# Norm tiles turned without their factors, and the factors applied in place per group and chunk

## Chip, cores and metric

One Trainium2 chip, all 8 cores, one program on each. A core has TensorE (matmuls, transposes), VectorE, ScalarE, GpSimd and SyncE, each with an instruction queue of its own, executed in order; semaphores order them among each other. Each core computes half of one of four samples: 2048 tokens of its own and 3 tiles of 128 tokens of the neighbour's half as far as it needs them. The metric is the device time of the slowest core in microseconds.

## What is computed

A layer of a diffusion backbone, `D` = 1024, for 4 samples of 4096 tokens with 256 context tokens each:

```python
mod = c_act @ w_mod + b_mod                       # six vectors of D per sample
sh1, sc1, gt1, sh2, sc2, gt2 = split(mod, 6)
h  = rms_norm(x, g1) * (1 + sc1) + sh1            # hc: the same for ctx, with its own vectors
q, k, v, a, g = split(h @ w_in, [512, 1024, 1536, 2048])
y_na = neighbourhood attention(q, k, v, hc's k and v)      # 8 heads, 8 x 16 window
y_cv = silu(layer_norm(depthwise_conv31(a * sigmoid(g))))
x  = x + gt1 * (concat(y_na, y_cv) @ w_out)
h2 = rms_norm(x, g2) * (1 + sc2) + sh2
x  = x + gt2 * conv_ffn(h2)                       # up, width-3 conv, silu gate, down
out = rms_norm(x, g_final)
```

## The kernel before

A planner, `schedule()`, writes one list of steps, `ORDER`. Every engine walks this list and does its part of each step, so an engine's order is the list's. There is no other scheduling: an eviction listed behind a long chain of VectorE comes after it.

**Front (0 to 295 us).** 19 tiles of 128 tokens in five groups (`GROUPS`: 4, 4, 4, 4 and 3 tiles) and two context tiles as a sixth. Of group 4 only one tile needs queries and GLU (`nq_of`: 128 columns). For a tile: `xload` (SyncE loads x into one of two buffers, waiting until the tile two ahead was normed), `norm` (ScalarE squares and sums, GpSimd makes the root, VectorE scales into one of two `xn`), `turn` (TensorE transposes 8 blocks of 128 x 128 into PSUM bank 3; VectorE multiplies by `A1` = g1 (1 + sc1) on the way to `hT` at line 875 and adds `SH1` in place at line 878). `A1` and `SH1` come from steps `modS` (128 small matmuls on `wmS`, the first 2048 columns of `w_mod`, loaded first) and `modA`. Then a group is projected: `k`, `q` (four steps each), `u` (GLU, four steps of two units: gate and value), `v` (a step for each tile). A unit is 8 matmuls. Its result lies in one of three PSUM banks in turn; k and u's value are evicted by VectorE, q, v and the gate (tanh) by ScalarE, and a unit waits for the eviction three units back. `hT` has two buffers. The turns of the next group are spread between the steps of a group (`prep`, every `every` steps).

**Conv and LayerNorm chains.** The GLU output is convolved in five blocks of 410 tokens. When the last GLU step of the block's last group is placed, a list `conv` gets: two `uload` steps (16 small DMAs), `conv` for four channel groups (32 matmuls each, banks 4 to 7), `convs` (sums on TensorE, then five VectorE instructions from `mean`, line 913), three `convr` (Newton rounds, nine VectorE instructions, lines 931 to 935), four `convt` (two VectorE instructions each, lines 945 and 948, then SiLU on ScalarE). After each projection step `pops` entries are taken from this list: one, and at the end two or three. The first score matmul waits for the context projections and so for all of VectorE's chain.

**Weights.** GpSimd issues, before anything else, the transfers (with a cast to bf16) of `wmS` in two parts and of `win` in the order keys, queries, GLU, values (line 1056). SyncE issues the x tiles, seven small tables at `modA` and the gate biases `gt1b`, `gt2b` (512 KB each) at step `w4`. Step `w4` also spreads the conv taps on VectorE (line 846).

**Second norm (456 to 534 us).** Per tile: `op` (output projection, 16 matmuls; VectorE adds x, line 997), `n2a` (ScalarE: square, root), `n2b` (VectorE reciprocal, ScalarE scales), `n2c` (TensorE transposes; VectorE multiplies by `A2` from PSUM into `h2T`, line 1008, and adds `SH2`, line 1011). Three steps `dscale` (line 1017) scale down weights on VectorE at tiles 9 to 11. `up` starts when all tiles are through. `h2T` has a column for the token before, so its tiles begin one element into a row.

## Time and profile before

| | us |
|---|---|
| median of 3 runs | 1024.41 (1023.17 to 1025.01) |
| span of the profiled execution, core 2, the slowest | 1017.5 |
| spans of the eight cores | 1010.5 to 1017.5 |
| weights of the factors landed, first projection, first scores | 40.4, 54.6, 294.5 |
| last output projection ended, up projection started | 525.9, 534.1 |

The profile records one execution. Its span reaches from the first to the last instruction of a core; the time of a run also holds what lies around it (6.9 us from this span to the median). PE is TensorE, DVE is VectorE, ACT ScalarE, POOL GpSimd, SP SyncE; a q behind a name is that engine's queue. L875 is line 875 of the kernel. In a timeline row the brackets hold how long the engine sat idle before the row's first instruction, and what released it.

### The profile page before, as it was taken

The numbers are of one execution on the slowest core, as the hardware profiler recorded it, in microseconds if no ns is written. First come the engines' busy times: TensorE is split into PE (matmuls) and PEld (weight loads), VectorE is DVE, ScalarE is ACT, GpSimd is POOL, SyncE is SP. The second block draws the span as 40 slices with busy tenths as digits, with TensorE's granted clock in tenths as the row PEclk, the third lists the DMA queues.
The fourth block names the chain that finished last, engine by engine and source line by source line (L and its number), as shares of the span: only waits on it lengthen the run. The fifth ranks groups of instructions, "written<-read, shape, count | busy, mean of one in ns | idle before, by whom it ended". The sixth has DMA issues, their size and how long they took to land.

```text
span 1017.5 us, 20025 instructions; the slowest of 8 cores (1010.5 to 1017.5 us)
## 1 busy us (share of the span) xinstructions
PE 880.8 (87%) x6820; PEld 497.8 (49%) x6820; DVE 704.6 (69%) x1092; ACT 537.4 (53%) x861; POOL 358.5 (35%) x399
## 2 busy tenths in 40 slices
PE   0289999898758877689979999999999999999993
PEld 0234444345337766664545545555555555555541
DVE  4355575666576888463997877976866866876786
ACT  1022333424558868575566555555555655555663
POOL 3012023022021212100005555665655646554773
PEclk9999999999878989799999999999999999999997
DMA  8996144252268636903413308034007008000224
GB/s 166 166 207 172 53 113 92 64 113 57 77 126 126 80 49 85 135 7 137 128 63 58 58 1 125 1 46 80 1 10 116 1 1 126 1 1 1 83 83 166
DMA packets 57029, 80.77 MB, mean 79 GB/s; under 512 B 4449, under 2 KB 41569, under 8 KB 56930
## 3 DMA queue, kind: packets, MB, share of 16 engines
q0 software_dynamic: 40512, 41.75, 27.8%
q1 hardware_dynamic: 16418, 37.73, 12.3%
q8 instruction: 58, 0.95, 0.4%
q14 instruction: 41, 0.34, 0.1%
HBM read 99.38 MB, written 8.39 MB: 106 GB/s over the span
## 4 chain that ended last, share of the span: by engine, by line
PE 66%; DVE 12%; ACT 7%; issue 7%; DMA 6%; POOL 1%; DVEq 0%; ACTq 0%; another core or an unknown queue 0%; POOLq 0%
PE psbig L681 13%; PE psbig L688 13%; PE psbig L702 13%; PE psbig L492 12%; ACT sb_pT L764 4%; DMA sb_wmS<-w_mod 4%; PE psbig L649 3%; PE psbig L575 3%; PE psbig L607 3%; DMA sb_wm<-w_mod 2%; PE psbig L620 2%; DVE sb_xm L1035 1%; DVE sb_gl L1023 1%; PE psbig L531 1%; DVE sb_xm L997 1%
## 5 line engine op out<-in xcount | busy, mean ns | idle before, releaser
L1111 POOL TENSOR_TENSOR sb_vl<-sb_vl,sb_v 128x410 f32<-128x410 f32 (+1 forms) x110 | 120.9, 1099 | 271.9 <-DVE sb_vl L1029 271.9
L702 PE MATMUL psbig<-sb_wdn,sb_hid 128*128 128x512 bf16 x704 | 166.6, 381 | 10.2 <-POOL sb_hid L1118 8.8
L681 PE MATMUL psbig<-sb_h2T,sb_wupg 128*128 128x412 bf16 (+1 forms) x880 | 172.5, 339 | 0.7 <-DVE sb_gl L1026 0.7
L688 PE MATMUL psbig<-sb_h2T,sb_wupv 128*128 128x412 bf16 (+1 forms) x880 | 171.4, 338 | 0.0
L492 PE MATMUL psbig<-sb_hT,sb_win 128*128 128x512 bf16 (+3 forms) x672 | 133.9, 353 | 12.0 <-DVE sb_hT L878 3.6
L1118 POOL TENSOR_TENSOR sb_hid<-sb_sl,sb_vl 128x410 bf16<-128x410 f32 (+1 forms) x110 | 133.0, 1209 | 23.1 <-POOL sb_vl L1111 22.8
L764 ACT ACTIVATE sb_pT<-psbig 128x896 bf16<-128x896 f32 (+1 forms) x136 | 118.2, 903 | 38.3 <-PE psbig L607 32.6
L799 ACT ACTIVATE sb_gl<-psbig,sb_fcb,sb_fcw 128x410 f32<-128x410 f32 (+1 forms) x110 | 75.8, 689 | 102.0 <-PE psbig L681 101.9
L681 PEld LDWEIGHTS psbig<-sb_h2T,sb_wupg 128*128 128x128 bf16 x880 | 86.2, 98 | 75.2 <-issue 2.9
L1035 DVE TENSOR_TENSOR sb_xm<-psbig,sb_xm 128x1024 f32<-128x1024 f32 x96 | 116.0, 1215 | 5.9 <-PE psbig L702 5.9
L688 PEld LDWEIGHTS psbig<-sb_h2T,sb_wupv 128*128 128x128 bf16 x880 | 86.1, 98 | 67.6 <-issue 0.7
L1023 DVE SCALAR_TENSOR_TENSOR sb_gl<-psbig,sb_fcw,sb_gl 128x410 f32<-128x410 f32 (+1 forms) x110 | 70.7, 643 | 61.4 <-ACT sb_gl L799 61.4
L702 PEld LDWEIGHTS psbig<-sb_wdn,sb_hid 128*128 128x128 bf16 x704 | 68.8, 98 | 89.2 <-issue 14.8
L803 ACT ACTIVATE sb_vl<-psbig,sb_fcb,sb_fcw 128x410 f32<-128x410 f32 (+1 forms) x110 | 76.0, 690 | 64.1 <-PE psbig L688 38.2
L492 PEld LDWEIGHTS psbig<-sb_hT,sb_win 128*128 128x128 bf16 x672 | 60.6, 98 | 78.8 <-issue 23.6
L1029 DVE SCALAR_TENSOR_TENSOR sb_vl<-psbig,sb_fcw,sb_vl 128x410 f32<-128x410 f32 (+1 forms) x110 | 70.6, 642 | 36.8 <-ACT sb_v L805 36.8
L1026 DVE SCALAR_TENSOR_TENSOR sb_gl<-psbig,sb_fcw,sb_gl 128x410 f32<-128x410 f32 (+1 forms) x110 | 70.9, 645 | 11.4
L962 DVE TENSOR_TENSOR sb_pT<-sb_pT,sb_Etab 128x640 bf16<-128x640 bf16 (+3 forms) x152 | 63.7, 444 | 14.9 <-ACT sb_pT L764 13.4
L807 ACT ACTIVATE sb_sl<-sb_gl 128x410 f32<-128x410 f32 (+1 forms) x110 | 59.8, 543 | 16.5 <-DVE sb_gl L1026 16.5
L1065 POOL TENSOR_SCALAR sb_rst<-sb_ssq 128x1 f32<-128x1 f32 x21 | 9.5, 452 | 162.9 <-ACT sb_xn L718 161.9
L805 ACT ACTIVATE sb_v<-psbig,sb_fcw 128x410 f32<-128x410 f32 (+1 forms) x110 | 65.4, 594 | 0.0
L649 PE MATMUL psbig<-sb_wout,sb_yT 128*128 128x512 bf16 x256 | 57.5, 379 | 0.9 <-DVE sb_xh L990 0.9
(133 smaller groups left out, 1165.7 us busy)
## 6 DMA issues: line engine op xcount, KB each, us to landing
sb_xt<-x SPq DMA_DIRECT2D x19, 512.0 KB, 5.2
sb_wm<-w_mod POOLq DMA_DIRECT2D x16, 512.0 KB, 6.2
sb_xr<-x SPq DMA_DIRECT2D x16, 512.0 KB, 3.7
out<-sb_xm SPq DMA_DIRECT2D x16, 512.0 KB, 2.7
sb_wupg<-w_up POOLq DMA_DIRECT2D x4, 1024.0 KB, 11.8
sb_wupv<-w_up POOLq DMA_DIRECT2D x4, 1024.0 KB, 17.4
sb_wdn<-w_down POOLq DMA_DIRECT2D x4, 1024.0 KB, 21.4
sb_bst<-btab SPq DMA_DIRECT2D x8, 448.0 KB, 5.6
```

What stands on the lines that cost most here:

```text
L492: mm = T.matmul(ps[:, 0:n], lhs(kc), rhs(kc), start=(kc == 0), stop=(kc == 7))
L649: mm = T.matmul(PS[b0 + half][:, :], yT[:, kc, t * 128:(t + 1) * 128], wout[:, kc, half * 512:(half + 1) * 512], start=(kc == 0), stop=(kc ...
L681: mm = T.matmul(PS[bg][:, 0:no + 2], wupg[s][:, kc, i * 128:(i + 1) * 128], h2T[:, kc, o0:o0 + no + 2], start=(kc == 0), stop=(kc == 7))
L688: mm = T.matmul(PS[bg + 1][:, 0:no + 2], wupv[s][:, kc, i * 128:(i + 1) * 128], h2T[:, kc, o0:o0 + no + 2], start=(kc == 0), stop=(kc == 7))
L702: mm = T.matmul(PS[b0 + half][:, :], hid[:, i, t * 128:(t + 1) * 128], wdn[s][:, i, half * 512:(half + 1) * 512], start=(i == 0), stop=(i ...
L764: A.activation(pT[n % 4][:, 0:w // 128, :].rearrange("p a b -> p (a b)"), PSBIG[:, b0 * 512:b0 * 512 + w], AF.Exp).then_inc(a_ex, 1)
L799: A.activation(gl[k][:, 0:no], PS[2 * k][:, 1:1 + no], AF.Identity, bias=fcb[:, j:j + 1], scale=fcw[:, j, 1:2]).then_inc(a_gl, 1)
L803: A.activation(vl[k][:, 0:no], PS[2 * k + 1][:, 1:1 + no], AF.Identity, bias=fcb[:, NFC + j:NFC + j + 1], scale=fcw[:, NFC + j, 1:2]).then ...
L1023: V.scalar_tensor_tensor(gl[k][:, 0:no], PS[2 * k][:, 0:no], fcw[:, j, 0:1], gl[k][:, 0:no], ALU.mult, ALU.add).then_inc(v_g1, 1)
L1035: V.tensor_tensor(xm[:, t, :], PSBIG[:, b0:b0 + 1024], xm[:, t, :], ALU.add).then_inc(v_dn, 1)
L1111: G.tensor_tensor(vl[k][:, 0:no], vl[k][:, 0:no], v2[k][:, 0:no], ALU.add).then_inc(g_va, 1)
L1118: G.tensor_tensor(hid[:, i, o0:o0 + no], sl[k][:, 0:no], vl[k][:, 0:no], ALU.mult).then_inc(g_hid, 1)
```

## The change

Four things. (1) `turn` only copies a transposed tile from PSUM to `hT`; a new step `hmod` scales and shifts the whole group in place, one instruction for each of the 8 channel chunks with the factors as per-partition scalars, and TensorE waits chunk by chunk. `modS` and `modA` move behind the four turns of group 0. (2) The same in the second norm: `n2c` copies, `h2mod` scales four tiles in 8 instructions. (3) `win` is loaded as keys, queries, values, GLU. (4) The order of the front is written out in `PARTS`: group 0's GLU comes after group 1's keys; a GLU step takes two entries of the `conv` list; the table step `w4` moves up to group 0's last key step.

```diff
+PARTS = [
+    [("k", 0), ("q", 0), ("v", 0), ("next", 1)],
+    [("k", 1), ("u", 0)],
+    [("u", 1), ("q", 1), ("v", 1), ("next", 2)],
+    [("u", 2), ("k", 2), ("q", 2), ("v", 2), ("next", 3)],
+    [("u", 3), ("k", 3), ("q", 3), ("v", 3), ("next", 4)],
+    [("u", 4), ("k", 4), ("q", 4), ("v", 4), ("next", 5)],
+    [("c", 5)],
+]
+H2G = [(1, 5), (5, 9), (9, 13), (13, 17)]
...
-    out = [("xload", 0), ("xload", 1)] + normed(0) + normed(1) + [("modS",), ("modA",), ("turn", 0)] + normed(2) + [("turn", 1)] + normed(3)
-    out += [("turn", 2), ("turn", 3)]
+    out = [("xload", 0), ("xload", 1)] + normed(0) + normed(1) + [("turn", 0)] + normed(2) + [("turn", 1)] + normed(3)
+    out += [("turn", 2), ("turn", 3), ("modS",), ("modA",), ("hmod", 0)]
...
-            steps = (ks + qs + us if g < 2 else us + ks + qs) + [("v", t0 + j) for j in range(ntl)]
...
+    last = len(GROUPS)
+    for part in PARTS:
+        steps, nxt = [], None
+        for kind, g in part:
+            if kind in ("k", "q", "u"):
+                steps += [(kind, g, ch) for ch in range(4)] if kind == "k" or nq_of(g) else []
+            elif kind == "v":
+                steps += [("v", GROUPS[g][0] + j) for j in range(GROUPS[g][1])]
+            elif kind == "c":
+                steps += [("kc", ch) for ch in range(4)] + [("vc", t) for t in range(2)]
+            elif kind == "next":
+                nxt = g
+        prep = []
+        if nxt is not None:
+            tiles = front_tiles(nxt)
+            prep = [normed(tiles[0])]
+            for j, i in enumerate(tiles):
+                prep += [[("turn", i)] + [x for t in tiles[j + 1:j + 2] for x in normed(t)]]
+            prep[-1] = prep[-1] + [("hmod", nxt)]
+        tail = nxt == last or nxt is None
+        if ("c", last) in part:
             out += [("eload", h) for h in range(8)]
-        every = 2 if g == len(GROUPS) - 1 else max(1, (len(steps) - 1) // max(1, len(prep)))
+        every = 2 if nxt == last else max(1, (len(steps) - 1) // max(1, len(prep)))
         for k, step in enumerate(steps):
             if prep and k % every == 0:
                 out += prep.pop(0)
             out += [step]
-            pops = 1
-            if g >= len(GROUPS) - 1 and conv and conv[0] and conv[0][0] in ("convr", "convt"):
+            pops = 2 if step[0] == "u" else 1
+            if tail and conv and conv[0] and conv[0][0] in ("convr", "convt"):
                 pops = 3 if conv[0][0] == "convr" else 2
             out += [x for x in conv[:pops] if x]
             conv = conv[pops:]
-            if g == len(GROUPS) and k >= 1:
+            if ("c", last) in part and k >= 1:
                 out += [("eexp", e) for e in (2 * k - 2, 2 * k - 1) if e < 8]
-            if step == ("u", 0, 3):
+            if step == ("k", 0, 3):
                 out += [("w4",)]
             if step[:1] == ("u",) and step[2] == 3:
...
-    out += [("n2b", 16), ("n2c", 14), ("n2c", 15), ("n2c", 16)]
+            out += n2c_steps(t - 2)
+    out += [("n2b", 16)] + n2c_steps(14) + n2c_steps(15) + n2c_steps(16)
     pend = []
...
+def n2c_steps(i):
+    return [("n2c", i)] + [("h2mod", n) for n, (lo, hi) in enumerate(H2G) if hi == i + 1]
...
         def last_read_h(g):
 
+            if g < 2:
+                return p_a, NTH[("u", g, 3)]
             return p_v, NTH[("v", GROUPS[g][0] + GROUPS[g][1] - 1)]
...
 
-            def project(use, n, lhs, rhs, done):
+            def project(use, n, lhs, rhs, done, g):
                 ps, emptied, count = proj_bank(use)
                 if emptied is not None:
                     q.wait_ge(emptied, count)
                 for kc in range(8):
+                    q.wait_ge(v_h, 8 * g + kc + 1)
                     mm = T.matmul(ps[:, 0:n], lhs(kc), rhs(kc), start=(kc == 0), stop=(kc == 7))
                 mm.then_inc(done, 1)
...
-                    q.wait_ge(v_h, front_tiles(g)[-1] + 1)
...
-                    q.wait_ge(v_h2, min((o0 + no) // 128, NOWN - 1) + 1)
+                    q.wait_ge(v_h2, 8 * (min((o0 + no) // 128, NOWN - 1) // 4 + 1))
...
                 elif kind == "turn":
                     i = step[1]
                     g = group_of(i)
-                    var, j = (0, i - front_tiles(g)[0]) if i < NT else (1, i - NT)
-                    hv = h_buf(g)[:, :, j * 128:(j + 1) * 128]
-                    q.wait_ge(v_A1, 1)
+                    j = i - front_tiles(g)[0]
                     q.wait_ge(p_tr, i + 1)
                     if g >= 2:
                         q.wait_ge(*last_read_h(g - 2))
-                    V.tensor_tensor(hv, PS[3].bitcast(BF16)[:, 0:1024].rearrange("p (c t) -> p c t", t=128),
-                                    A1[:, :, var:var + 1].broadcast_to([128, 8, 128]), ALU.mult).then_inc(v_hm, 1)
-                    q.wait_ge(v_hm, i + 1)
-                    V.tensor_tensor(hv, hv, SH1[:, :, var:var + 1].broadcast_to([128, 8, 128]), ALU.add).then_inc(v_h, 1)
+                    V.tensor_copy(h_buf(g)[:, :, j * 128:(j + 1) * 128],
+                                  PS[3].bitcast(BF16)[:, 0:1024].rearrange("p (c t) -> p c t", t=128)).then_inc(v_hm, 1)
+                elif kind == "hmod":
+                    g = step[1]
+                    var, n = int(g == len(GROUPS)), len(front_tiles(g)) * 128
+                    q.wait_ge(v_A1, 1)
+                    q.wait_ge(v_mod, 3)
+                    q.wait_ge(v_hm, front_tiles(g)[-1] + 1)
+                    for kc in range(8):
+                        hv = h_buf(g)[:, kc, 0:n]
+                        V.tensor_scalar(hv, hv, A1[:, kc, var:var + 1], SH1[:, kc, var:var + 1], ALU.mult, ALU.add).then_inc(v_h, 1)
...
                 elif kind == "n2c" and step[1] >= 1:
                     i = step[1]
-                    hv = h2T[:, :, 1 + (i - 1) * 128:1 + i * 128]
+                    q.wait_ge(p_n2, i + 1)
+                    V.tensor_copy(h2T[:, :, 1 + (i - 1) * 128:1 + i * 128],
+                                  PS[6 + (i + 1) % 2].bitcast(BF16)[:, 0:1024].rearrange("p (c t) -> p c t", t=128)).then_inc(v_hm2, 1)
+                elif kind == "h2mod":
+                    lo, hi = H2G[step[1]]
                     q.wait_ge(v_A2, 1)
-                    q.wait_ge(p_n2, i + 1)
-                    V.tensor_tensor(hv, PS[6 + (i + 1) % 2].bitcast(BF16)[:, 0:1024].rearrange("p (c t) -> p c t", t=128),
-                                    A2[:].unsqueeze(2).broadcast_to([128, 8, 128]), ALU.mult).then_inc(v_hm2, 1)
-                    q.wait_ge(v_hm2, i)
-                    V.tensor_tensor(hv, hv, SH2[:].unsqueeze(2).broadcast_to([128, 8, 128]), ALU.add).then_inc(v_h2, 1)
+                    q.wait_ge(v_mod, 5)
+                    q.wait_ge(v_hm2, hi - 1)
+                    for kc in range(8):
+                        hv = h2T[:, kc, 1 + (lo - 1) * 128:1 + (hi - 1) * 128]
+                        V.tensor_scalar(hv, hv, A2[:, kc:kc + 1], SH2[:, kc:kc + 1], ALU.mult, ALU.add).then_inc(v_h2, 1)
...
-            for n0, n1, landed in ((512, 1024, d_wk), (0, 512, d_wq), (1536, 2560, d_wag), (1024, 1536, d_wv)):
+            for n0, n1, landed in ((512, 1024, d_wk), (0, 512, d_wq), (1024, 1536, d_wv), (1536, 2560, d_wag)):
```

## Rows read from the trace of the kernel before

**Rows 1.** The page's first part: busy time, share of the span, instructions

```profile
PE 880.8 (87%) x6820; PEld 497.8 (49%) x6820; DVE 704.6 (69%) x1092; ACT 537.4 (53%) x861; POOL 358.5 (35%) x399
```

**Rows 2.** Waits of TensorE, 0 to 100 us: us in total, times, longest

```profile
PE psbig L492 <- DMA sb_win<-w_in: 1.9, 1, 1.9
```

**Rows 3.** DMA issues at 4.4, 7.0 and 12.8 us: KB, us from issue to landing

```profile
sb_win<-w_in POOLq DMA_DIRECT2D x1, 1024.0 KB, 43.4
...
sb_win<-w_in POOLq DMA_DIRECT2D x1, 1024.0 KB, 74.5
...
sb_xt<-x SPq DMA_DIRECT2D x1, 512.0 KB, 10.0
```

**Rows 4.** DMA queues, 48 to 58 us: packets, MB, share of 16 engines

```profile
q0 software_dynamic: 906, 1.17, 79.1%
q1 hardware_dynamic: 288, 1.05, 29.7%
```

**Rows 5.** SyncE's queue, 0 to 110 us: start us, us, instruction

```profile
18.26 0.48 SPq L1144 DMA_DIRECT2D sb_fcb<-fcbT  x1
46.37 35.61 SPq L1141 DMA_DIRECT2D sb_xt<-x  x6
82.03 0.43 SPq L1147 DMA_DIRECT2D sb_gt1b<-bmodG  x1
```

**Rows 6.** TensorE, 20 to 110 us: start us, us, instruction, idle before

```profile
40.43 0.99 PE L503 MATMUL psbig<-sb_ccb,sb_wmS 128*128 128x2 bf16 x32 [4.47 <-DMA sb_wmS<-w_mod]
...
54.63 7.77 PE L492 MATMUL psbig<-sb_hT,sb_win 128*128 128x512 bf16 x24 [2.91 <-DVE sb_hT L878]
...
96.24 5.34 PE L492 MATMUL psbig<-sb_hT,sb_win 128*128 128x512 bf16 x24 [0.66 <-DVE sb_hT L878]
...
101.87 3.62 PE L492 MATMUL psbig<-sb_hT,sb_win 128*128 128x512 bf16 x16
```

**Rows 7.** VectorE, 245 to 300 us, same columns

```profile
246.04 1.23 DVE L875 TENSOR_TENSOR sb_hT<-psbig,sb_A 128x1024 bf16<-128x1024 bf16 x1 [1.06 <-PE psbig L531]
...
250.64 0.58 DVE L913 TENSOR_SCALAR sb_mean<-psbig 128x410 f32<-128x410 f32 x1
...
254.09 0.58 DVE L931 TENSOR_TENSOR sb_tm<-sb_tm 128x410 f32<-128x410 f32 x1
...
260.74 0.64 DVE L945 SCALAR_TENSOR_TENSOR sb_tm<-psbig,sb_cbT,sb_mean 128x410 f32<-128x410 f32 x1 [0.18 <-DVE sb_rsd L935]
```

**Rows 8.** TensorE, 160 to 300 us, same columns

```profile
189.57 1.89 PE L492 MATMUL psbig<-sb_hT,sb_win 128*128 128x512 bf16 x8 [1.40 <-ACT sb_vaug L742]
...
233.35 0.61 PE L492 MATMUL psbig<-sb_hT,sb_win 128*128 128x128 bf16 x8 [1.39 <-ACT sb_vaug L742]
...
235.14 1.57 PE L575 MATMUL psbig<-sb_u,sb_w 128*32 128x410 bf16 x32
...
261.53 2.92 PE L575 MATMUL psbig<-sb_u,sb_w 128*32 128x409 bf16 x32 [6.60 <-DVE sb_tm L945]
...
294.51 0.38 PE L607 MATMUL psbig<-sb_qT,sb_kT 128*128 128x128 bf16 x4 [2.23 <-DVE sb_qT L956]
```

**Rows 9.** Lines 977 and 954: duration ns min/median/max, first and last start

```profile
L977 DVE COPY sb_yT<-psbig x17: 424/425/425, 312.9 to 455.6; 128x512 bf16<-128x512 bf16 x17
...
L954 DVE COPY sb_qB<-sb_qT x17: 291/292/1025, 293.1 to 432.1; 64x512 bf16<-64x512 bf16 x17
```

**Rows 10.** VectorE, 500 to 545 us

```profile
527.97 1.22 DVE L997 TENSOR_TENSOR sb_xm<-psbig,sb_xr 128x1024 f32<-128x1024 f32 x1
...
539.09 0.64 DVE L1023 SCALAR_TENSOR_TENSOR sb_gl<-psbig,sb_fcw,sb_gl 128x410 f32<-128x410 f32 x1
```

**Rows 11.** TensorE, 498 to 625 us

```profile
525.73 0.61 PE L665 MATMUL psbig<-sb_ident,sb_xn 128*128 128x128 bf16 x8
...
532.16 2.13 PE L665 MATMUL psbig<-sb_ident,sb_xn 128*128 128x128 bf16 x16 [3.05 <-ACT sb_xn L786]
534.08 2.95 PE L681 MATMUL psbig<-sb_h2T,sb_wupg 128*128 128x412 bf16 x8
```

More of the change, by code:

```diff
@@ L105, in schedule @@
 def schedule():
-    out = [("xload", 0), ("xload", 1)] + normed(0) + normed(1) + [("modS",), ("modA",), ("turn", 0)] + normed(2) + [("turn", 1)] + normed(3)
-    out += [("turn", 2), ("turn", 3)]
+    out = [("xload", 0), ("xload", 1)] + normed(0) + normed(1) + [("turn", 0)] + normed(2) + [("turn", 1)] + normed(3)
+    out += [("turn", 2), ("turn", 3), ("modS",), ("modA",), ("hmod", 0)]
     conv = []
-    for g in range(len(GROUPS) + 1):
-        nxt = front_tiles(g + 1) if g < len(GROUPS) else []
-        prep = [normed(nxt[0])] if nxt else []
-        for j, i in enumerate(nxt):
-            prep += [[("turn", i)] + [x for t in nxt[j + 1:j + 2] for x in normed(t)]]
-        if g == len(GROUPS):
-            steps = [("kc", ch) for ch in range(4)] + [("vc", t) for t in range(2)]
-        else:
-            t0, ntl = GROUPS[g]
-            ks = [("k", g, ch) for ch in range(4)]
-            qs = [("q", g, ch) for ch in range(4)] if nq_of(g) else []
-            us = [("u", g, ch) for ch in range(4)] if nq_of(g) else []
-            steps = (ks + qs + us if g < 2 else us + ks + qs) + [("v", t0 + j) for j in range(ntl)]
-        if g == len(GROUPS):
+    last = len(GROUPS)
[19 more added lines that the diff above has]
+        if ("c", last) in part:
             out += [("eload", h) for h in range(8)]
-        every = 2 if g == len(GROUPS) - 1 else max(1, (len(steps) - 1) // max(1, len(prep)))
+        every = 2 if nxt == last else max(1, (len(steps) - 1) // max(1, len(prep)))
         for k, step in enumerate(steps):
@@ L535, in pe @@
                     n, h = GROUPS[g][1] * 128, h_buf(g)
[L536 removed]
                     q.wait_ge(d_wk, 16)
[L538 removed]
+                    project(step, n, lambda kc: win[:, kc, 512 + ch * 128:640 + ch * 128], lambda kc: h[:, kc, 0:n], p_k, g)
                 elif kind == "q":
@@ L542, in pe @@
                     q.wait_ge(d_wq, 16)
-                    project(step, n, lambda kc: win[:, kc, ch * 128:(ch + 1) * 128], lambda kc: h[:, kc, 0:n], p_q)
+                    project(step, n, lambda kc: win[:, kc, ch * 128:(ch + 1) * 128], lambda kc: h[:, kc, 0:n], p_q, g)
                 elif kind == "u":
@@ L546, in pe @@
                     n, h = nq_of(g), h_buf(g)
-                    q.wait_ge(v_h, front_tiles(g)[-1] + 1)
                     q.wait_ge(d_wag, 16)
-                    project(("gate", g, ch), n, lambda kc: win[:, kc, 2048 + ch * 128:2176 + ch * 128], lambda kc: h[:, kc, 0:n], p_g)
-                    project(step, n, lambda kc: win[:, kc, 1536 + ch * 128:1664 + ch * 128], lambda kc: h[:, kc, 0:n], p_a)
+                    project(("gate", g, ch), n, lambda kc: win[:, kc, 2048 + ch * 128:2176 + ch * 128], lambda kc: h[:, kc, 0:n], p_g, g)
+                    project(step, n, lambda kc: win[:, kc, 1536 + ch * 128:1664 + ch * 128], lambda kc: h[:, kc, 0:n], p_a, g)
                 elif kind == "v":
```

12 lines of the change are left out of this document (5 added, 7 removed).

## Prediction

> **What bounds the kernel now.** Three views, in this order. The page's first part: TensorE is busy for 87% of the span and VectorE for 69% [rows 1]. So what counts is where TensorE stands still, and what ends each wait. The timeline of the first 110 us shows the first answer, DMA: the last quarter of the weights behind the modulation factors lands at 40.4 us, the first projection starts at 54.63, and one more wait, of 1.9 us, is for projection weights [rows 2, 6]. The timeline of 100 to 300 us shows the second, the LayerNorm chain of VectorE: the wait of 6.60 us at 261.5, and a stretch after it that ends with the first score matmul at 294.51 [rows 8]. The timeline around 530 us shows a third: TensorE waits for a normed tile that VectorE made late [rows 11]. Feed-forward from 534 us on is not touched.
>
> I take the profiled span, 1017.5 us; the median of the runs is 1024.41, 6.9 us more, which I carry over unchanged.
>
> **Start, removed.** Before, transposes follow the factors: from 40.43 to 54.63 lie the last factor matmuls, four transposes, eight multiply and add passes of 1.23 us. Now only factors and eight short scalings stand there, and the first needs one scaling alone. By VectorE the projection could start near 43. The added waits are one for each of the eight chunks, before the first unit of a group only; behind TensorE's waits its next steps, behind VectorE's the evictions. From group 1 on a scaling of 0.22 us stays ahead of a matmul step of 0.22, so after the first chunk they cost nothing.
>
> **Start, what takes its place.** The key weights land at 4.4 + 43.4 = 47.8 us [rows 3], and they come later now. A tile of x is loaded when the tile two ahead of it is normed, and tiles 2 and 3 are no longer held behind the factors. Tile 2 lands at 12.8 + 10.0 = 22.8 [rows 3], so tile 4 is asked for near 26 and tile 5 near 31, where SyncE's queue before stood still until 46.37 [rows 5]. A tile costs 1.5 us of all engines (1.05 MB, two tiles, took 29.7% of 10 us [rows 4]). Two of them: factors 43.4, key weights 50.8, first projection 51.0. That is 3.6 us gained, not 11.
>
> The rest of the stream: the last weights land at 7.0 + 74.5 = 81.5 [rows 3]. The two gate biases, asked for at 82.03 before [rows 5], move to the fourth key step and so ahead of the GLU weights; they are 512 KB each and cost as a tile, 3.0 us, and tile 9 comes in too, 1.5 us. The last weights, now GLU's, land at 86.0. Value weights I put at 70. TensorE: a projection unit (8 matmuls on 512 columns) takes 1.73 us (24 take 5.34, 16 take 3.62 [rows 6]), the first three 2.4 us more. k0 51.0 to 60.5 with one transpose, q0 to 68.3, wait to 70, v0 to 77.4, k1 to 84.3, wait to 86.2, u0 to 100.0. Before, the same 24 units and four transposes were done at 101.87 + 1.73 - 0.45 = 103.15. Gain 3.1 us. Ends: 5.6 if GLU's weights are in time, minus 1 if SyncE's line is late. In that line the seven small tables (last asked for at 18.26 before [rows 5]) now stand behind tiles 4 and 5, and the tap table of 4.4 us on VectorE waits for them, with tiles 5 to 7 behind it. I expect them near 58 us, in time for 60.6. Later than 62, the turn of tile 6 and all of q0 wait.
>
> The Trainium skill ("DMA: Bandwidth & Descriptors", section on queues, rings and completion order) says that each DMA engine takes turns between its queues, packet by packet. Where rows 4 show about 30% for SyncE's queue, equal turns would bring tiles 6 and 7 some 4 us earlier; the sum moves by under 0.5 us, since GLU's weights still end the stream at 86.
>
> **LayerNorm chains, moved.** I walked each part step by step, in the order that the new list gives. A chain is 3.4 us from mean to the first round, 6.6 to the first scaled channel (three rounds of three), then four pairs of 1.25 (twice the 0.64 of the first, less an overlap): 15 us in all [rows 7]. A turn before takes 2.5 us of VectorE. Now: line 977 copies 512 bf16 from PSUM in 0.425 us; taking 0.16 of it as fixed, 1024 take 0.69, 0.61 start to start. Line 954 copies 512 bf16 within SBUF in 0.29 [rows 9]; a scaling is a one-source form of that size, 0.22 start to start, eight take 1.75. Bounds: 0.6 as a 1024-pass of 1.23 [rows 7], and 0.43 per scaling as line 977. In the five blocks:
> - Block 0 now runs behind v1 and u2 instead of u1: a wait of 0.5 us for a gate's eviction, before 0.
> - Block 1, at the step from group 2 to 3: channels start after tile 15 and its eight scalings. Before 2.8 us of waits (1.40 is the first [rows 8]), now 2.0: 0.8 gained.
> - Block 2 lies inside group 3: the fourth key unit waits 1.85 us for a bank that the eviction behind two rounds frees.
> - Block 3 is the bad place. It runs behind the four GLU steps of group 4, which has only 128 query columns: a unit there takes 0.6 us (233.35 [rows 8]), so all four steps give 4.2 us of work for a chain of 15 that also has two turns, a norm and the context scalings in it. Evictions queue behind it: the keys start at 14.5 us from the part's start, their fourth ends at 23.2, with 11.5 us of waiting where before 7.5 were.
> - Block 4 keeps its chain at the end, but starts one context unit later. From the part's start I get 25.3 (queries), 35.0 (values and three conv steps), 39.7 (sums), 42.2, 48.9, 55.5 (channels, context keys and values between them), 56.9 (first scores).
> Before, values of group 3 ended at 231.96 (233.35 less 1.39) and the scores began at 294.51: 62.55, of which four conv steps of 1.5 [rows 8] are now done earlier: 56.55. Blocks 2 to 4 together then cost 1.85 + 56.9 - 56.55 = 2.2 more. Sum over the blocks: 0.5 - 0.8 + 2.2 = 1.9 us lost. Ends: 3 us gained if TensorE's waits merge, 8 lost if block 3's is not absorbed in block 4's, or if copies run at the upper bound.
>
> **Second norm.** Per tile VectorE does a residual (1.14), a reciprocal and two passes: 3.66 against 3.9 of TensorE; three scalings of the down weights put it behind by 2 us, and it starts the last residual at 527.97 where TensorE ended at 525.9 [rows 10, 11]. Now 1.14 + 0.07 + 0.61 + 0.44 = 2.3; the backlog is gone, the residual starts at 526.0, the chain behind it (square, root, scale, transposes) is ScalarE's and unchanged, and the up projection starts at 532.1 instead of 534.08. VectorE is then free at 534.4, not 539.09, which saves a further 0.2 in the first steps. Gain 2.2; ends 0.5 and 3.5.
>
> The Trainium skill ("VectorE: DVE Perf Modes", walkthrough of the modes) asks for 4-byte alignment before two bf16 elements go at once, and the second norm's tiles begin one element into a row. No row of before shows such a copy. By it the copy would take what line 875's pass takes and a scaling 0.43, 3.1 us per tile: still under TensorE's 3.9, and 0.3 us of the gain would go.
>
> **Sum.** 1017.5 - 3.1 + 1.9 - 2.2 = 1014.1 of span; 1024.4 - 3.4 = 1021.0 as a time.
>
> **Rivals.**
> - As summed: a small gain, 1018 to 1022.3. Chance 0.38.
> - The stream is not the bound after the first weights: TensorE finds value and GLU weights waiting, 5.6 at the start, chains at minus 2, norm 3: 1024.4 - 10.6 = 1014. For it: only 1.9 us of weight waits before [rows 2]. Against: three transfers of 512 KB are pulled ahead of the last weights. Chance 0.22.
> - Block 3's chain decides, slower: the eviction of the GLU values in group 4 behind the rounds leaves TensorE idle, and the same wait returns whole in block 4 instead of overlapping the work left. One such wait of 6.6 [rows 8] on top gives 1021.0 + 6.6 = 1027.6. It decides from where the chains cost 5.3 us or more, net. For it: 15 us of chain over 4.2 of work. Against: there the chain replaces an existing stall of 6.60. Chance 0.22.
> - The change does not do what it says: weights later by what transposes save, scalings as dear as the passes, no backlog left to remove, within 2 us of 1024.4. Chance 0.18.
>
> A difference under 0.2% (2 us) cannot be told from none here. Faster: 0.38 + 0.22 = 0.60. Same 0.18, slower 0.22. The range takes in both outer cases with a margin of 1 to 1.5: 1013 to 1029.
>
> **What would show it.** First projection at 51, key weights' landing ending the wait; gate projections of group 0 after k1, starting at 86 on a DMA; turn copies at 0.6 to 0.7 us and scalings near 0.29; an idle stretch of TensorE of over 10 us in group 4's GLU and keys; the first score matmul 1 us earlier than 294.5; the up projection starting 6.2 us after the last op step's matmuls (532.1 less 525.9) instead of 8.2. It is wrong if the first scores come before 290 or after 298, or if the scalings cost over 0.4 us.

## The result and the profile after

| | before | after |
|---|---|---|
| median, us | 1024.71 (1023.17 to 1072.26, 4 runs) | 1033.09 (1032.38 to 1034.58, 4 runs) |
| ratio of the runs, 95% interval | 1 | 1.0091 [1.0074, 1.0108] |
| span of the profiled execution, core 2 in both | 1017.5 | 1031.3 |
| mean span of the eight cores | 1014.5 | 1025.4 |

The changed kernel is slower by 0.91%, 9.3 us. (The run of 1072.26 fell in a slower state of the chip, in which the cores of a die run longer at a lower granted clock, and is in no ratio.) The profiled execution took 1032.38 us. The page's first part, against [rows 1]: VectorE lost 40 us of work, and TensorE does the same work in a longer span.

```profile
PE 880.3 (85%) x6747; PEld 499.1 (48%) x6820; DVE 665.1 (64%) x1135; ACT 537.8 (52%) x861; POOL 350.8 (34%) x399
```

Milestones of TensorE show where the time went. Each is the start of the first instruction of its kind, read from the timelines of all eight cores and averaged; one core alone differs from the mean by up to 5 us, in the last row by up to 7.

| mean of eight cores, us | before | after | difference of the step |
|---|---|---|---|
| first projection | 53.9 | 50.5 | -3.4 |
| first scores | 294.3 | 305.3 | +14.3 |
| first output projection | 454.0 | 463.9 | -1.0 |
| first up projection | 530.8 | 539.0 | -1.7 |
| end | 1014.5 | 1025.4 | +2.7 |

So the start is earlier, the second norm shorter, and the stretch between first projection and first scores takes all of it back and 11 us more. The last row is that execution's own: feed-forward lasted 486.4 us in it, and 483.2 to 484.2 in before and in each of the twelve experiments.

The timeline of TensorE, 45 to 85 us (start us, us, engine, line, operation, idle before). It is to be held against [rows 6].

```profile
52.12 5.98 PE L517 MATMUL psbig<-sb_hT,sb_win 128*128 128x512 bf16 x15 [9.60 <-DMA sb_win<-w_in]
...
68.64 0.61 PE L556 MATMUL psbig<-sb_ident,sb_xn 128*128 128x128 bf16 x8 [2.74 <-DVE sb_xn L887]
...
74.10 0.61 PE L556 MATMUL psbig<-sb_ident,sb_xn 128*128 128x128 bf16 x8 [1.40 <-DVE sb_xn L887]
...
81.45 3.83 PE L517 MATMUL psbig<-sb_hT,sb_win 128*128 128x512 bf16 x17
```

The factors no longer hold the first projection; the key weights do, at 52.12. Its first sixteen matmuls (fifteen of them are in the record) take 5.98 us, where sixteen take 3.62 later. Turns 6 and 7 then wait 2.74 and 1.40 us for normed tiles. From 81.45 on nothing waits: k1 and u0 are 96 matmuls of 0.216 us, so the 24 units that prediction and kernel share are done at 102.2 us, against 103.15 before. SyncE's queue shows why weights and tiles are late: six tiles of x have gone out by 31.9 us, where before four had, up to 46.37 [rows 5]. The seven small tables went out behind them, the last at 35.77.

```profile
2.44 29.43 SPq L1172 DMA_DIRECT2D sb_xt<-x  x6
...
35.77 0.48 SPq L1175 DMA_DIRECT2D sb_fcb<-fcbT  x1
...
60.60 0.44 SPq L1178 DMA_DIRECT2D sb_gt1b<-bmodG  x1
```

TensorE, 228 to 310 us, group 4 and the context. It is to be held against the last four of [rows 8].

```profile
241.37 1.07 PE L517 MATMUL psbig<-sb_hT,sb_win 128*128 128x128 bf16 x16
...
251.01 0.61 PE L517 MATMUL psbig<-sb_hT,sb_win 128*128 128x128 bf16 x8 [2.13 <-DVE sb_ub L923]
258.60 1.01 PE L517 MATMUL psbig<-sb_hT,sb_win 128*128 128x128 bf16 x8 [6.99 <-ACT sb_sg L759]
260.52 1.01 PE L556 MATMUL psbig<-sb_ident,sb_xn 128*128 128x128 bf16 x8 [0.90 <-DVE sb_xn L887]
261.32 6.17 PE L517 MATMUL psbig<-sb_hT,sb_win 128*128 128x384 bf16 x24
...
276.13 1.57 PE L597 MATMUL psbig<-sb_u,sb_w 128*32 128x409 bf16 x32 [2.18 <-DMA sb_u<-sb_ub]
...
305.89 0.59 PE L629 MATMUL psbig<-sb_qT,sb_kT 128*128 128x128 bf16 x4 [11.44 <-DVE sb_qT L983]
```

The reader is to see three things. First, the GLU steps and transposes of group 4 take 20 us for 8 us of matmuls, with one wait of 6.99 us for the gate's eviction. Second, the keys after it come at a low clock: 24 matmuls in 6.17 us. In the kernel before the same 24 took 4.06:

```profile
245.77 4.06 PE L492 MATMUL psbig<-sb_hT,sb_win 128*128 128x384 bf16 x24
```

The windows of the changed kernel (us, busy time and instructions of PE, PEld, DVE, ACT and POOL, granted clock, DMA share, GB/s) show the clock, a mean of the levels 2.4 and 1.2 GHz, after ScalarE and VectorE had kept TensorE idle:

```profile
251.00:261.00 10.00, 2.10 (x21) 1.73 (x22) 6.62 (x12) 1.93 (x4) 0.74 (x2) 0.54 0.00 1
261.00:268.00 7.00, 6.49 (x29) 3.11 (x27) 5.58 (x15) 2.34 (x4) 3.22 (x6) 0.68 0.33 62
```

Third, the wait of 6.60 us of [rows 8] ahead of block 4's convolution has become one of 2.18, for the copies of its input, and the stretch ends in a single wait of 11.44 us. Before, two waits stood at that place, 2.23 us of [rows 8] and this one for the eviction of the context keys, 7.6 us together:

```profile
285.74 6.54 PE L492 MATMUL psbig<-sb_win,sb_hT 128*128 128x512 bf16 x16 [5.33 <-DVE sb_kcT L902]
```

The longer wait is no loss of its own: from the end of the sums on TensorE to the first scores pass 16.8 us (289.08 to 305.89), before 18.3 (276.25 to 294.51). The time is lost ahead of it. What holds the eviction is seen on ScalarE and VectorE, 240 to 266 us:

```profile
242.04 0.60 ACT L774 ACTIVATE sb_sqb<-psbig,sb_cbT 128x410 bf16<-128x410 f32 x1
242.53 1.06 ACT L740 ACTIVATE sb_xn<-sb_xt 128x1024 bf16<-128x1024 f32 x1
...
256.53 0.73 ACT L779 ACTIVATE sb_yT<-sb_tm,sb_lnbT,sb_lngT 128x410 bf16<-128x410 f32 x1 [9.63 <-DVE sb_tm L975]
257.17 1.04 ACT L740 ACTIVATE sb_xn<-sb_xt 128x1024 bf16<-128x1024 f32 x1
...
258.20 0.25 ACT L759 ACTIVATE sb_sg<-psbig 128x128 f32<-128x128 f32 x1
```

```profile
244.89 0.75 DVE L887 TENSOR_SCALAR sb_xn<-sb_xt,sb_rst 128x1024 bf16<-128x1024 f32 x1 [14.97 <-POOL sb_rst L1098]
...
245.64 0.58 DVE L940 TENSOR_SCALAR sb_mean<-psbig 128x410 f32<-128x410 f32 x1
...
259.51 0.75 DVE L887 TENSOR_SCALAR sb_xn<-sb_xt,sb_rst 128x1024 bf16<-128x1024 f32 x1 [2.47 <-POOL sb_rst L1098]
```

The queues are in order on both engines. The gate's eviction (L759, 258.20) stands behind the square of norm 20 (257.17), this behind the first SiLU of block 3 (256.53), this behind VectorE's chain up to the first normalized channel (245.64 to 256.4), and the chain behind norm 19, whose square stood behind the evictions of the last convolution of block 3. VectorE had been idle for 14.97 us before it began.

The second norm, TensorE and VectorE, 526 to 546 us, against [rows 10, 11]:

```profile
531.54 3.62 PE L671 MATMUL psbig<-sb_wout,sb_yT 128*128 128x512 bf16 x15
...
540.15 1.01 PE L687 MATMUL psbig<-sb_ident,sb_xn 128*128 128x128 bf16 x8 [3.98 <-ACT sb_xn L808]
...
542.15 2.95 PE L703 MATMUL psbig<-sb_h2T,sb_wupg 128*128 128x412 bf16 x8
```

```profile
...
533.36 2.69 DVE L1042 TENSOR_SCALAR sb_h2T<-sb_h2T,sb_A,sb_SH 128x512 bf16<-128x512 bf16 x8
535.96 1.22 DVE L1024 TENSOR_TENSOR sb_xm<-psbig,sb_xr 128x1024 f32<-128x1024 f32 x1
```

From the end of the output projection (531.54 + 3.62) to the first up projection are 7.0 us, before 8.2. The last residual starts 0.8 us after TensorE ended, since a set of eight scalings stands ahead of it.

### The profile page after: what moved, and what is told of

Read it like the earlier page. It is cut to its first block, busy times and chain, and to the rows that moved or that the text cites. A ratio compares the mean times of both kernels' runs of the same rounds, so it can differ in the third digit from the quotient of the medians.

```text
span 1031.3 us, 20009 instructions; the slowest of 8 cores (1018.2 to 1031.3 us)
## 1 busy us (share of the span) xinstructions
PE 880.3 (85%) x6747; PEld 499.1 (48%) x6820; DVE 665.1 (64%) x1135; ACT 537.8 (52%) x861; POOL 350.8 (34%) x399
## 3 DMA queue, kind: packets, MB, share of 16 engines
q0 software_dynamic: 40512, 41.75, 27.3%
## 4 chain that ended last, share of the span: by engine, by line
PE 62%; DVE 11%; DMA 9%; ACT 8%; issue 7%; POOL 1%; SPq 1%; DVEq 0%; ACTq 0%; POOLq 0%
PE psbig L703 13%; PE psbig L710 13%; PE psbig L724 13%; PE psbig L517 9%; PE psbig L671 5%; DMA sb_win<-w_in 5%; ACT sb_pT L786 4%; PE psbig L597 3%; PE psbig L629 2%; DMA sb_wm<-w_mod 2%; DVE sb_xm L1066 1%; DMA sb_bst<-btab 1%; PE psbig L642 1%; DMA sb_xt<-x 1%; DVE sb_pT L989 1%
## 5 line engine op out<-in xcount | busy, mean ns | idle before, releaser
L724 PE MATMUL psbig<-sb_wdn,sb_hid 128*128 128x512 bf16 x663 | 162.8, 387 | 12.2 <-POOL sb_hid L1149 9.0
L1096 POOL TENSOR_SCALAR sb_rst<-sb_ssq 128x1 f32<-128x1 f32 x21 | 4.0, 189 | 201.4 <-ACT sb_xn L740 201.2
L642 PE MATMUL psbig<-sb_vaug,sb_pT 128*128 128x65 bf16 x664 | 46.0, 200 | 20.9 <-DVE sb_pT L989 11.5
```

The source lines that it names most:

```text
L724: mm = T.matmul(PS[b0 + half][:, :], hid[:, i, t * 128:(t + 1) * 128], wdn[s][:, i, half * 512:(half + 1) * 512], start=(i == 0), stop=(i ...
```

## The experiments

Twelve kernels, each timed in five rounds beside the kernel before on its chip. The milestones are means of eight cores as above.

| run | ratio to before, 95% interval | first projection | first scores | first up |
|---|---|---|---|---|
| the change | 1.0091 [1.0074, 1.0108] | 50.5 | 305.3 | 539.0 |
| n2_only | 0.9982 [0.9971, 0.9992] | 53.8 | 294.7 | 528.9 |
| old_order | 1.0023 [1.0013, 1.0034] | 50.6 | 299.5 | 533.0 |
| order_only | 1.0215 [1.0199, 1.023] | 53.6 | 315.6 | 553.1 |
| one_pop | 1.0020 [1.0009, 1.003] | 50.3 | 297.0 | 532.0 |
| late_b3 | 0.9992 [0.9983, 1.0001] | 50.6 | 297.1 | 530.8 |
| near_b4 | 1.0135 [1.0119, 1.0151] | 50.5 | 308.9 | 543.9 |
| old_hold | 0.999 [0.998, 0.9999] | 45.7 | 297.3 | 531.2 |
| late_b3_hold | 1.006 [1.0047, 1.0072] | 45.7 | 304.2 | 537.5 |
| order_late | 1.0119 [1.0102, 1.0136] | 55.0 | 309.4 | 546.5 |
| early_b3_near | 1.0099 [1.0084, 1.0115] | 51.9 | 309.3 | 543.6 |
| early_old | 1.0055 [1.0041, 1.007] | 46.2 | 305.9 | 540.5 |
| late_b3_w4 | 1.0001 [0.9989, 1.0013] | 50.4 | 297.8 | 531.4 |

**n2_only: the second norm alone.** On the kernel before:

```diff
-            out += [("n2c", t - 2)]
+            out += n2c_steps(t - 2)
```

with the n2c and h2mod steps of the changed kernel.

> The kernel before with only the second norm changed (copies without factors, four sets of eight in-place scalings). In the changed kernel the first GLU-up matmul came 7.0 us after the last output projection matmul, against 8.2 us before on the slowest core. Theory A (this part gains, and the loss is elsewhere): 1 to 2.2 us faster than the kernel before, first scores near 294. Rival (the scalings crowd VectorE at the end of the output projection and give nothing back): within 0.5 us of before.

Measured: 1.8 us faster. The step from first output projection to first up projection is 75.2 us instead of 76.7; no other step moved by more than 0.7. Theory A holds for this part.

**old_order: the passes alone.** On the changed kernel:

```diff
-    [("k", 0), ("q", 0), ("v", 0), ("next", 1)],
-    [("k", 1), ("u", 0)],
-    [("u", 1), ("q", 1), ("v", 1), ("next", 2)],
+    [("k", 0), ("q", 0), ("u", 0), ("v", 0), ("next", 1)],
+    [("k", 1), ("q", 1), ("u", 1), ("v", 1), ("next", 2)],
...
-            pops = 2 if step[0] == "u" else 1
+            pops = 1
```

and the weights' and the tap table's old places. The factor steps stay behind the four turns, as in the change.

> The changed kernel with the step order, the weight order and the one convolution step per projection of the kernel before: what is left of the change is the turn copies and the in-place scalings, in both norms. Theory A (the order of the steps costs the time, through the LayerNorm chain that lands beside group 4's GLU): first scores at 291 to 295 and 1020 to 1024 us, as fast as before or up to 4 us faster. Rival B (the scalings themselves cost, since each group's projections now wait for a chain of eight at 0.33 us after the last tile): first scores at 300 or later, 1029 or more.

Measured: 1.0023, 2.3 us slower than before, first scores at 299.5: between the two. With the second norm's 1.8 us taken off, the first norm's copies and scalings cost 4.1 us in the old order, though the first projection starts 3.3 us earlier. Not through the scalings: no wait of TensorE in this run is for them. TensorE, 45 to 90 us:

```profile
50.90 7.42 PE L514 MATMUL psbig<-sb_hT,sb_win 128*128 128x512 bf16 x24 [7.70 <-DMA sb_win<-w_in]
...
75.27 5.46 PE L514 MATMUL psbig<-sb_hT,sb_win 128*128 128x512 bf16 x16 [7.42 <-DMA sb_win<-w_in]
```

The kernel before, 60 to 80 us:

```profile
73.81 3.61 PE L492 MATMUL psbig<-sb_hT,sb_win 128*128 128x512 bf16 x16 [1.88 <-DMA sb_win<-w_in]
```

The GLU weights end the second wait 1.5 us later than before. Sixteen matmuls after it take 5.46 us in place of 3.61: TensorE had stood 7.42 us instead of 1.88, and from 70 to 80 us the mean granted clock was 0.66. That is 1.5 and 1.8 us, 3.3 of the 4.1 (the traces are of core 1 and core 2).

**order_only: the order alone.** The kernel before with PARTS, the new weight order and the doubled pace; turns still multiply and add.

> The kernel before, its tiles still turned with factors, given the step order, the weight order and the two convolution steps per GLU step of the changed kernel. Theory A (order costs): slower than before by 8 to 13 us, first scores at 303 to 308. Rival B (scalings cost): within 3 us of before, first scores under 298.

Measured: 1.0215, 22 us slower. The order costs more than the change as a whole, so in this order the passes win back 12.7 us, 1.8 of it in the second norm; in the old order they cost 2.3 (old_order). Theory A, above its range.

**one_pop: the pace.** On the changed kernel:

```diff
-            pops = 2 if step[0] == "u" else 1
+            pops = 1
```

> The changed kernel with one convolution step after each GLU step in place of two, all else left. Theory A in the form that the doubled pace pushes block 3's convolution and its LayerNorm into group 4's four short GLU steps: 5 to 10 us faster than the changed kernel, the 7 us wait of TensorE for the gate eviction in group 4 gone. Rival C (the cost is where the last block's input copies and the bias tables are asked for, behind group 4's values): within 3 us of the changed kernel.

Measured: 1.0020, 7.3 us faster than the change. Theory A. But the wait was not gone: block 3's channels now meet the same GLU steps, and block 4 comes as late as in the change. TensorE, 228 to 300 us:

```profile
237.15 1.01 PE L517 MATMUL psbig<-sb_hT,sb_win 128*128 128x128 bf16 x8 [5.37 <-ACT sb_sg L759]
...
265.38 2.92 PE L597 MATMUL psbig<-sb_u,sb_w 128*32 128x409 bf16 x32 [6.10 <-DVE sb_tm L972]
297.53 0.58 PE L629 MATMUL psbig<-sb_qT,sb_kT 128*128 128x128 bf16 x4 [11.44 <-DVE sb_qT L983]
```

**late_b3: block 3's place.** On the changed kernel:

```diff
-            pops = 2 if step[0] == "u" else 1
-            if tail and conv and conv[0] and conv[0][0] in ("convr", "convt"):
+            pops = 0 if step[:2] == ("u", 4) else 2 if step[0] == "u" else 1
+            if tail and pops and conv and conv[0] and conv[0][0] in ("convr", "convt"):
```

> The changed kernel with no convolution step during group 4's four GLU steps: the sums, rounds and normalized copies of block 3 follow group 4's keys, and everything from there on stands step for step as in the kernel before; the doubled pace in groups 1 to 3 stays. Theory A (block 3's chain in front of group 4's GLU eviction, and block 4's chain one step later than before, cost the time): 7 to 10 us faster than the changed kernel, the 7.0 us wait for the gate eviction gone, the 11.4 us wait at the first scores down to 2 to 4. Rival D (the doubled pace costs in groups 2 and 3 too, through evictions of ScalarE and VectorE): only 2 to 4 us faster than the changed kernel.

Measured: 0.9992, 10.1 us faster than the change, at the top of theory A's range; rival D is out. TensorE, 240 to 300 us:

```profile
243.19 0.61 PE L517 MATMUL psbig<-sb_hT,sb_win 128*128 128x128 bf16 x8 [1.11 <-ACT sb_sg L759]
...
264.71 2.92 PE L597 MATMUL psbig<-sb_u,sb_w 128*32 128x409 bf16 x32 [6.24 <-DVE sb_tm L972]
289.30 5.09 PE L517 MATMUL psbig<-sb_win,sb_hT 128*128 128x512 bf16 x16 [5.33 <-DVE sb_kcT L929]
297.71 0.38 PE L629 MATMUL psbig<-sb_qT,sb_kT 128*128 128x128 bf16 x4 [3.32 <-DVE sb_qT L983]
```

The wait of 6.99 us is gone, the one of 11.44 is again two, of 5.33 and 3.32, and the 6.24 for the normalized copies is back. TensorE's waits over 0.4 us from group 4's first matmul to the first scores sum to 18.4 us here, to 27.3 in the change and to 16.3 before. The edit moves two things at once: block 3's chain, and with it block 4's, which is back at its old step. one_pop, which has block 4 as late as the change, is 2.9 us slower than this run.

**near_b4: block 4 earlier, block 3 left.**

```diff
-                        conv = loads + conv + [None] * max(0, 6 - len(conv))
+                        conv = loads + conv + [None] * max(0, (6 if b < 4 else 3) - len(conv))
```

> The changed kernel with three empty steps instead of six ahead of block 4's convolution, so that block 4's convolution starts at a query step of group 4 and its chain three steps earlier; block 3 stays where the change put it. If the 11.4 us wait at the first scores is the late start of block 4's chain, 3 to 6 us faster than the changed kernel and that wait is 5 us or less. If the late copies of block 4's input hold the convolution instead, the wait moves there and the time stays within 2 us of the changed kernel.

Measured: 1.0135, slower still, by 4.5 us. The wait moved to the input copies, as the second reading had it, and was larger than it allowed. TensorE, 270 to 312 us:

```profile
276.39 2.93 PE L597 MATMUL psbig<-sb_u,sb_w 128*32 128x409 bf16 x32 [5.22 <-DMA sb_u<-sb_ub]
```

SyncE asks for block 4's copies once group 4's last GLU value is evicted: at 264.15 us here, 264.24 in the change, but at 249.31 in late_b3. So block 3's place also sets when block 4 can start; the empty steps were what covered the copies.

**old_hold and late_b3_hold: x tile 4 held.** On old_order and on late_b3, in SyncE's xload step:

```diff
+                    if i == 4:
+                        q.wait_ge(d_wk, 16)
                     q.wait_ge(v_xn, i - 1)
```

> The run with the old order and in-place scalings, with one wait more: tile 4 of x (and all behind it on the same queue) is asked for once the key weights have landed, as late as the kernel before did it of itself (46 us). Theory E (x tiles 4 and 5 pulled ahead of the input weights cost the old order its start: GLU weights at 75.3 us instead of 73.8, then sixteen matmuls in 5.46 us instead of 3.61): 2 to 4 us faster than the same kernel without the wait, first scores at 295 to 297. Rival (the scalings between groups cost it): within 1 us of it.

> Both edits at once on the changed kernel: block 3 after group 4's keys, and tile 4 of x held until the key weights have landed. In this order the value weights come before the GLU weights and no projection waited for either, so the hold can win only at the first projection (51.5 to about 50) and may cost where tiles 4 to 7 come late for group 1: within 2 us of the run with block 3 moved alone. If the late x tiles cost more than that, turns 4 to 7 wait longer for the norm than the 2.7 and 1.4 us of the changed kernel.

Measured: old_hold 0.999, 3.4 us faster than old_order. This is in theory E's range (the first scores, at 297.3, are just outside theirs): most of the 4.1 us that the first norm's passes cost in the old order goes when tiles 4 and 5 no longer run ahead of the weights. But the hold does not just restore the old timing. The first projection starts at 45.7, which is 8.2 us earlier than before, and the first scores still come 3.0 us later than before. The hold also takes: TensorE, old_hold, 43 to 80 us:

```profile
45.60 6.82 PE L514 MATMUL psbig<-sb_hT,sb_win 128*128 128x512 bf16 x24 [5.80 <-DMA sb_win<-w_in]
58.02 1.01 PE L553 MATMUL psbig<-sb_ident,sb_xn 128*128 128x128 bf16 x8 [5.60 <-DVE sb_xn L884]
...
71.71 1.89 PE L514 MATMUL psbig<-sb_hT,sb_win 128*128 128x512 bf16 x8 [1.93 <-DMA sb_win<-w_in]
```

late_b3_hold went the other way, 1.006 against 0.9992: the first projection 4.9 us earlier, the first scores 7.1 later. Its turns 4 and 6 wait 5.54 and 7.30 us for late tiles, as its last sentence feared (in late_b3 turns 6 and 7 wait 2.74 and 2.61), and it missed its "within 2 us". In the new order group 1 is needed sooner, so the same hold that helps one order harms the other.

**order_late: passes and place apart.** order_only with late_b3's edit.

> The kernel before, its tiles turned with factors, with the step order, weight order and doubled pace of the changed kernel, but block 3's sums and rounds after group 4's keys as in the run with block 3 moved. Against the order-alone run (22 us slower than before) it gives the price of block 3's place with the old passes; against the run with block 3 moved it gives what copies and in-place scalings are worth once the order is mended, 1.8 us of it the second norm's. Theory A (place and passes compete for the same VectorE time in group 4): 8 to 14 us slower than before would leave 9 to 15 us to the place. If the scalings are worth nothing of themselves in a mended order, 2 to 4 us slower than before.

Measured: 1.0119, 12.2 us slower than before. With it there is a square of four (ratios times 1022 us):

| us to before | block 3 in group 4's GLU | block 3 behind it | the place |
|---|---|---|---|
| turns with factors (order_only, order_late) | +22.0 | +12.2 | 9.8 |
| copies and scalings (the change, late_b3) | +9.3 | -0.8 | 10.1 |
| the passes | 12.7 | 13.0 | |

Place and passes add up; they do not compete, which that part of theory A supposed. The place is worth 10 us with either. Order and passes do not add up: alone they cost 22.0 us (order_only) and 2.3 us (old_order), and together, as the change, 9.3. So the copies and scalings pay in the new order only. TensorE of order_late, to be held against [rows 8]:

```profile
194.04 6.34 PE L510 MATMUL psbig<-sb_hT,sb_win 128*128 128x512 bf16 x15 [3.35 <-ACT sb_vaug L760]
...
277.12 2.92 PE L593 MATMUL psbig<-sb_u,sb_w 128*32 128x409 bf16 x32 [6.59 <-DVE sb_tm L963]
```

This is core 4 and before is core 2. At the start of group 3 it is 4.5 us behind before (189.57), at block 4's convolution 15.6 (261.53): 11 us are lost inside groups 3 and 4, where the new order runs each convolution step up to two steps earlier. late_b3 (core 6) on the same stretch, 188.12 to 264.71, loses 4.6. Of the 6.5 us between the two, 2.9 are the low clock of the first sixteen matmuls: what follows them starts 6.5 us after them in order_late and 3.6 in late_b3, after waits of 3.35 and 2.95. What carries the rest was not taken apart.

**early_b3_near and early_old: the chains earlier.** On the changed kernel, and (without the doubled GLU steps) on old_hold:

```diff
-            pops = 2 if step[0] == "u" else 1
+            pops = 0 if step[:2] == ("u", 4) else 2 if step[0] == "u" or step[:2] in (("k", 3), ("q", 3)) else 1
```

and three empty steps ahead of block 4's convolution. The edit holds late_b3's rule for group 4 too.

> The changed kernel with block 3 moved the other way: two convolution steps after each key and query step of group 3 as well, so that block 3 is finished before group 4's GLU, none during it, and block 4's convolution after three empty steps in place of six. The waits that all runs so far share are 6.2 us of TensorE for block 3's normalized copies ahead of block 4's convolution, 5.3 for the context keys' eviction and 3.3 at the first scores. If they are the lateness of the two chains, 3 to 10 us faster than the run with block 3 moved behind (0.999 of before). Rival (the rounds, now among group 3's evictions, hold kT and the query copies there): no gain, the waits for kT and the values grow by what the others lose.

> The same placement of blocks 3 and 4 on the kernel with the old order, in-place scalings in both norms and x tile 4 held (0.999 of before): block 3's convolution and rounds by the end of group 3's values, its normalized copies after group 4's keys, block 4's convolution two steps earlier than before. If the lateness of the chains is what is left: 3 to 8 us faster than before. Rival as for the other run: within 1 us of 0.999.

Measured: 1.0099 and 1.0055, 10.9 us slower than late_b3 and 6.6 slower than old_hold. Both expectations fell: neither gain nor rival. TensorE of early_b3_near, 200 to 300 us:

```profile
225.59 5.66 PE L597 MATMUL psbig<-sb_u,sb_w 128*32 128x410 bf16 x64 [4.26 <-DMA sb_u<-sb_ub]
...
275.33 2.92 PE L597 MATMUL psbig<-sb_u,sb_w 128*32 128x409 bf16 x32 [6.47 <-DMA sb_u<-sb_ub]
```

The wait for block 3's normalized copies is gone, and waits for the copies of the GLU values through DRAM stand in its place, 4.26 us ahead of block 3's convolution and 6.47 ahead of block 4's; in early_old the second is 7.02. SyncE asks for its eight copies of a block over 9.6 us in the change, and the convolution is ready before them.

**late_b3_w4: the tap table's place.** On late_b3:

```diff
-            if step == ("k", 0, 3):
+            if step == ("v", 0):
                 out += [("w4",)]
```

> The run with block 3 moved behind group 4's keys, and the 4.42 us pass that spreads the convolution weights built after the first value projection, in place of after the fourth key projection, where it stood ahead of norm 6 and the turn of tile 6 waited 2.74 us. If that pass is what the turn waits for, TensorE's 2.74 us wait ahead of tile 6 is gone and the time falls by 1 to 3 us, to 0.996 to 0.998 of before, unless the late x tile 7 (a wait of 2.61 us next) takes it up: then within 1 us of 0.999.

Measured: 1.0001, within 1 us of late_b3, the second case. TensorE, 60 to 90 us:

```profile
68.20 0.61 PE L556 MATMUL psbig<-sb_ident,sb_xn 128*128 128x128 bf16 x8 [2.07 <-DVE sb_xn L887]
...
86.96 3.26 PE L517 MATMUL psbig<-sb_hT,sb_win 128*128 128x512 bf16 x8 [2.65 <-DMA sb_win<-w_in]
```

Turn 6 waits no more; turn 7 waits 2.07 us and the GLU weights 2.65 at 86.96, with eight matmuls at 0.41 us each after it. Once the wait behind the tap pass goes, the stream of weights holds the start.

## Why the prediction was wrong

It said 1021.0, a gain of 3.4 us; the time is 1033.09, a loss of 9.3 us by the ratio. Both signs of being wrong that it named are there: the first scores come at 305.9, after 298, and a scaling takes 0.41 us, over 0.4. What came is the first half of the third rival: block 3's chain holds the evictions in group 4, at a price that was put too low. Its second half, the wait returning whole in block 4, did not come: from the end of the sums to the first scores 17.2 us were predicted and 16.8 measured. By steps:

- **What bounds the kernel**: weights at the start, LayerNorm chains to 300 us, the residual's backlog. The differences lie there.
- **Turn copies and scalings.** Copies 0.68 us, as predicted. Eight scalings take 2.67 us, not 1.75: 0.32 start to start, under the bound of 0.43. Line 954 of [rows 9], a copy of 64 partitions with one source and no arithmetic, was the wrong neighbour. Alone this costs little, 0.9 us once for each set.
- **Start**: key weights and first projection right to 1.1 us (52.12 for 51.0), GLU weights too (7.0 + 80.2 = 87.2 for 86.0). The 24 units end at 102.2, a gain of 1.0 for 3.1. The low clock of the first units cost what I allowed, 2.4 us: from the first matmul to the instruction after the sixteenth pass 5.8 us, later 3.5. What the sum lacked are 1.1 us of a later start, and two waits for normed tiles, 2.74 and 1.40, where it had 3.6 us of waits for weights. The tables were not late, as I had feared: the last was asked for at 35.77 and landed 15.5 us later. The turn of tile 6 waited all the same, because the tap pass itself (62.7 to 67.1 us) stands ahead of norm 6 on VectorE.
- **Blocks 0 to 2**: 0.5, 2.0 and 1.85 us of waits predicted; 0.82, 2.95 and 2.03 measured.
- **Block 3, the step that failed.** From group 4's start the keys were to begin at 14.5 us, the queries to end at 25.3, values and convolution at 35.0, the sums at 39.7, the scores to begin at 56.9. Measured from 241.37: 20.0, 30.9, 42.9, 47.7, 64.5. The 5.5 us are lost before the keys. Up to the fourth key unit I had 11.5 us of waiting and no term for the clock; the waits were 13.7, and matmuls and transposes behind the long one ran at the low clock, the first 24 of the keys in 6.17 us for 4.06. The chain started 4.3 us into the part, behind norm 19. Norm 20's square, with the gate's eviction behind it, stood behind a SiLU that waits for the chain. I had walked VectorE's queue with care and ScalarE's hardly. Two more are block 4's input copies, late by the same cause. late_b3 shows the step by undoing it: 10.1 us, of 12.7 between forecast and result.
- **The sum of the chains**: +1.9 us predicted. The stretch from unit 24 to the scores took 203.7 us instead of 191.4 on core 2: +12.3. Of this miss of 10.4 us, 7.6 lie behind group 4's start (64.5 for 56.9).
- **Second norm**: 2.2 predicted, 1.8 by the run of it alone, inside its ends. The up projection starts 7.0 us after the output projection, not 6.2, because the third set of scalings stands ahead of the last residual.
- **Rivals**: "the stream is not the bound" had its condition met, for no projection waited for value or GLU weights; but turns 6 and 7 waited for their tiles instead. "Block 3's chain decides" had 0.22 and 1027.6; I priced it as one more wait of 6.6, while it came with a low clock for the keys and late copies for block 4.

The second norm's tiles begin one bf16 element into a row, and the prediction had weighed what that could cost. The Trainium skill ("VectorE: DVE Perf Modes", walkthrough of the modes) asks for 4-byte alignment for two results per cycle. The trace shows no cost: copies take 0.686 us into aligned rows (L895) and 0.678 into the second norm's (L1033), scalings of 512 take 0.408 (L905) and 0.414 (L1042).

```profile
L895 DVE COPY sb_hT<-psbig 128x1024 bf16<-128x1024 bf16 x21 | 14.4, 686 | 14.2 <-PE psbig L556 14.2
L1033 DVE COPY sb_h2T<-psbig 128x1024 bf16<-128x1024 bf16 x16 | 10.9, 678 | 2.0 <-PE psbig L687 2.0
L1042 DVE TENSOR_SCALAR sb_h2T<-sb_h2T,sb_A,sb_SH 128x512 bf16<-128x512 bf16 x32 | 10.8, 414 | 0.8 <-DVE sb_h2T L1033 0.5
L905 DVE TENSOR_SCALAR sb_hT<-sb_hT,sb_A,sb_SH 128x512 bf16<-128x512 bf16 x32 | 10.7, 408 | 0.5 <-DVE sb_SH L864 0.2
...
L1004 DVE COPY sb_yT<-psbig 128x512 bf16<-128x512 bf16 x17 | 7.2, 424 | 10.9 <-PE psbig L650 10.9
```

What the runs leave: the second norm alone has the lowest ratio, 0.9982 of before; late_b3 and old_hold, which carry the first norm's part too, are at 0.999, and the three intervals overlap. A mix that wins more was not found, and why the new order costs 11 us in groups 3 and 4 with the old passes stays open.

## What to carry to other kernels

When work is reordered, walk the queue of every engine that shares it, not only of the busy one: here a gate's eviction of 0.25 us stood behind 11 us of a chain by way of two instructions of the quiet engine. Put a long chain beside steps that give as much matmul time as it takes; beside four steps of 1 us it costs itself, then again through the loads that its delay holds back. Moving a chain earlier helps only as far as its own inputs are there: in early_b3_near the convolutions waited 4.26 and 6.47 us for theirs. And an engine made faster at the start asks for its next loads sooner: see what they go ahead of, and expect that a hold that is right for one order is wrong for another.
